# A decoder layer on one core: the output projection one step later, its low-part weights made earlier, and another order in attention

## The diff under test

The order in forgetting attention changes on three engines: on TensorE the pieces behind a unit come behind the scores and ahead of the flip for every unit; on VectorE the first half of `rope` follows the copies of the flipped output; on ScalarE the next unit's exponentials come ahead of the copies of a projection. In the last pair's first unit one piece of the projection instead of four stands ahead of the turn, and three behind it. The low parts of the output weights are made in forgetting attention as their high parts come, six by GpSimd and two by VectorE, instead of all eight by GpSimd in the mix stage, where TensorE's wait for them goes. The output projection, and the LayerNorm behind it, run one step further behind (`MIX` is 2 instead of 1), in one step more.

```diff
--- before.py
+++ after.py
@@ -60,9 +60,10 @@
     LAST_FOX_PROJECTED |= {3 * j + 1: (j, 0), 3 * j + 2: (j, 1)}
     LAST_FOX_TURNED[3 * j + 2] = j
     LAST_FOX_SECOND[3 * j + 3] = j
-LAST_FOX_SHARES[0] = (KD // 2, 0)
+LAST_FOX_SHARES[0] = (1, KD // 2 - 1)
 LAST_FOX_SHARES[3 * PAIRS] = (1, 0)
 OUT_CASTS = {11: (0, 1, 2), 12: (3, 4, 5), 13: (6,), 15: (7,)}
+OUT_LOW_BY_POOL = KD - 2
 X_GROUPS = ((0, 1), (1, 1), (2, 3), (5, 3))
 
 
@@ -102,12 +103,6 @@
     neg_sink: object
 
 
-def raw_output_weights(early):
-
-    at = [3 * KD * P + D_MODEL * c for c in range(6)] + [D_MODEL, 2 * D_MODEL]
-    return [early[:, first:first + D_MODEL] for first in at]
-
-
 def attention_phase(nc, x_t, w_fox, w_swa, w_skv, w_forget, b_forget, sinks, w_out, consts, mixed_t, wide, early,
                     x1_t, ident, iota, local):
 
@@ -126,7 +121,7 @@
         w_raw = flat(0, 3 * KD * P).rearrange("p (j c n) -> p j c n", j=3, c=KD)
         at = 3 * KD * P
         w_pair = flat(at, 6 * KD * P).bitcast(BF16).rearrange("p (k h j c n) -> p k h j c n", k=2, h=2, j=3, c=KD)
-        w_o_raw = raw_output_weights(early)
+        w_o_raw = [flat(at + D_MODEL * c, D_MODEL) for c in range(6)] + [flat(D_MODEL * c, D_MODEL) for c in (1, 2)]
         at += 6 * KD * P
         w_sq = flat(at, 2 * KD * P).bitcast(BF16).rearrange("p (k h c n) -> p k h c n", k=2, h=2, c=KD)
         at += 2 * KD * P
@@ -171,7 +166,7 @@
         p_psum = ctx.enter_context(nc.psum_tensor("p_psum", [P, 512], F32))
         s_flat = [s_psum[k][:, :, :].rearrange("p a b -> p (a b)") for k in range(2)]
 
-        w_o_in, w_o_hi = sem("w_o_in"), sem("w_o_hi")
+        w_o_in, w_o_hi, w_o_lo = sem("w_o_in"), sem("w_o_hi"), sem("w_o_lo")
         x_in = [sem(f"x_in{c}") for c in range(len(X_GROUPS))]
         w_first_in, const_in, w_pair_in = sem("w_first_in"), sem("const_in"), sem("w_pair_in")
         const_made = sem("const_made")
@@ -393,40 +388,31 @@
                     pe.wait_ge(out_scaled, UNITS * pair + u)
                     flip()
 
-                def project(pair, kp, last, first, end):
-
-                    if last:
-                        for piece in range(first, end):
-                            project_swa(piece // (2 * KD + 2), piece // (2 * KD + 2) % 2,
-                                        piece % (2 * KD + 2), piece % (2 * KD + 2) + 1)
-                    else:
-                        project_fox(pair + 1, 1 - kp, first, end)
-
                 def attend(pair, kp, last=False):
                     done = 0
                     for u in range(UNITS):
-                        ahead, behind = LAST_FOX_SHARES[u] if last else FOX_SHARES[u]
-                        project(pair, kp, last, done, done + ahead)
-                        done += ahead
-                        turn(pair, u)
-                        if u >= 1:
-                            values(pair, kp, u - 1)
-                        elif past(pair):
-                            values(pair - 1, 1 - kp, UNITS - 1)
-                        if last and u in LAST_FOX_TURNED:
-                            project(pair, kp, last, done, done + behind)
-                            done += behind
-                            behind = 0
-                        if u % 2 == 0 and u + 2 < UNITS:
-                            scores(pair, kp, u + 2)
-                        elif u % 2 == 0 and not last:
-                            scores(pair + 1, 1 - kp, 0)
+                        for part, pieces in enumerate(LAST_FOX_SHARES[u] if last else FOX_SHARES[u]):
+                            if last:
+                                for piece in range(done, done + pieces):
+                                    project_swa(piece // (2 * KD + 2), piece // (2 * KD + 2) % 2,
+                                                piece % (2 * KD + 2), piece % (2 * KD + 2) + 1)
+                            else:
+                                project_fox(pair + 1, 1 - kp, done, done + pieces)
+                            done += pieces
+                            if part == 0:
+                                turn(pair, u)
+                                if u >= 1:
+                                    values(pair, kp, u - 1)
+                                elif past(pair):
+                                    values(pair - 1, 1 - kp, UNITS - 1)
+                                if u % 2 == 0 and u + 2 < UNITS:
+                                    scores(pair, kp, u + 2)
+                                elif u % 2 == 0 and not last:
+                                    scores(pair + 1, 1 - kp, 0)
                         if u >= 2 and u % 2 == 0:
                             flip_fox(pair, u)
                         elif u == 0 and past(pair):
                             flip_fox(pair - 1, UNITS)
-                        project(pair, kp, last, done, done + behind)
-                        done += behind
                     if last:
                         values(pair, kp, UNITS - 1)
                         flip_fox(pair, UNITS)
@@ -519,6 +505,11 @@
                     dve.tensor_reduce(neg_max[:, u % PROBS, 0:1], probs[:, u % PROBS, 0:length], AX.X, ALU.max,
                                       negate=True).then_inc(max_done, 1)
 
+                def w_o_low(c):
+
+                    dve.wait_ge(w_o_hi, c + 1)
+                    dve.tensor_tensor(xt[:, 1, c], w_o_raw[c], xt[:, 0, c], ALU.subtract).then_inc(w_o_lo, 1)
+
                 def scale_out(pair, u):
                     hh, n = u % 2, UNITS * pair + u
                     cols = slice(HEAD_DIM * hh, HEAD_DIM * hh + HEAD_DIM)
@@ -541,15 +532,17 @@
                             scale_out(pair, u - 1)
                         elif past(pair):
                             scale_out(pair - 1, UNITS - 1)
-                        if last and u in LAST_FOX_TURNED:
-                            rope(LAST_FOX_TURNED[u], 0)
                         if u >= 2 and u % 2 == 0:
                             copy_flipped(pair, kp, (u - 2) // 2)
                         elif u == 0 and past(pair):
                             copy_flipped(pair - 1, 1 - kp, TILES - 1)
+                        if last and u in LAST_FOX_TURNED:
+                            rope(LAST_FOX_TURNED[u], 0)
                     if last:
                         scale_out(pair, UNITS - 1)
                         copy_flipped(pair, kp, TILES - 1)
+                        for c in range(OUT_LOW_BY_POOL, KD):
+                            w_o_low(c)
 
                 dve.wait_ge(bcast_copied, FOX_HEADS + 1)
                 bias_and_max(0, 0)
@@ -574,6 +567,10 @@
                     pool.tensor_copy(split[:, 0], raw_w).then_inc(pair_hi, 1)
                     pool.wait_ge(pair_hi, n + 1)
                     pool.tensor_tensor(split[:, 1], raw_w, split[:, 0], ALU.subtract).then_inc(pair_lo, 1)
+                for c in range(OUT_LOW_BY_POOL):
+                    pool.wait_ge(w_o_hi, c + 1)
+                    pool.tensor_tensor(xt[:, 1, c], w_o_raw[c], xt[:, 0, c], ALU.subtract).then_inc(w_o_lo, 1)
+
             @block.scalar
             def _(act):
                 def copy_chunk(pair, kp, chunk):
@@ -655,15 +652,15 @@
 
                 def attend(pair, kp, last=False):
                     for u in range(UNITS):
+                        if u + 1 < UNITS:
+                            exponentials(pair, u + 1)
+                        elif not last:
+                            exponentials(pair + 1, 0)
+                        if last and u in LAST_FOX_PROJECTED:
+                            copy_raw(*LAST_FOX_PROJECTED[u])
                         if not last and u in FOX_PROJECTED:
                             copy_chunk(pair + 1, 1 - kp, FOX_PROJECTED.index(u))
-                        if u + 1 < UNITS:
-                            exponentials(pair, u + 1)
-                        if last and u in LAST_FOX_PROJECTED:
-                            copy_raw(*LAST_FOX_PROJECTED[u])
                         copy_turned(pair, u)
-                        if u + 1 == UNITS and not last:
-                            exponentials(pair + 1, 0)
                         if last and u in OUT_CASTS:
                             if u == min(OUT_CASTS):
                                 act.wait_ge(chunk_done, (FOX_CHUNKS + SWA_CHUNKS) * PAIRS - 2)
@@ -712,7 +709,6 @@
         sum_step, inv_made, values_done, out_scaled = sem("sum_step"), sem("inv_made"), sem("values_done"), sem("out_scaled")
         out_turned, out_high, out_copied = sem("out_turned"), sem("out_high"), sem("out_copied")
         eps_set, mix_done, summed, stats_done = sem("eps_set"), sem("mix_done"), sem("summed"), sem("stats_done")
-        w_o_low = sem("w_o_low")
         moments_done, std_done, rstd_step = sem("moments_done"), sem("std_done"), sem("rstd_step")
         centred, x1_done, turned = sem("centred"), sem("x1_done"), sem("turned")
         x1_t_ready, hi_ready, lo_ready = sem("x1_t_ready"), sem("hi_ready"), sem("lo_ready")
```

(8 more changed lines are left out.)

## The program it belongs to

```python
proj = x @ w_in[l]
ff = proj[..., OFF_FF:OFF_SQ] + b_forget[l]
sq = rope(...); sk = rope(...)
...
fox_out = forgetting_attention(fq, fk, fv, ff)             # 8 heads x 64, causal, with a forget bias
swa_out = sliding_window_attention(sq, sk, sv, swa_sinks)  # 8 heads x 64, window 128, 2 key/value heads
mix = jnp.concatenate([fox_out, swa_out], axis=-1) @ w_out[l]
x = layer_norm(ALPHA * x + mix, ln1_g[l], ln1_b[l])
ffn = peer_ffn(x, w_query[l], sub_keys[l], expert_u[l], expert_v[l])   # top 16 of 128^2 experts, 8 heads
x = layer_norm(ALPHA * x + ffn, ln2_g[l], ln2_b[l])
```

## Where the time went without the edit

| | |
|---|---|
| time, median of 3 runs | 2814.72 us (2814.54 to 2815.24) |
| profiled execution | 2815.24 us, span 2813.1 us |
| TensorE matmul busy (share of the span) | 2601.9 us (92%) |
| VectorE busy | 2268.9 us (81%) |
| GpSimd busy | 1310.9 us (47%) |
| ScalarE busy | 921.4 us (33%) |
| chain that ended last | PE 54%, issue 8%, DVE 8%, POOL 4%, DMA 3%, ACT 1% |

### Profiler output for the unedited kernel

One profiled execution on the slowest core, in us unless ns is written; L12 is line 12 of the kernel. 1 busy time (PEld: TensorE's weight loads), 2 busy tenths in 40 slices (PEclk: granted clock), 3 DMA queues, 4 the chain that ended last, 5 costly groups with the idle time before them and its releaser, 6 DMA issues.

```text
span 2813.1 us, 47360 instructions
## 1 busy us (share of the span) xinstructions
PE 2601.9 (92%) x17459; PEld 1700.7 (60%) x17459; DVE 2268.9 (81%) x4534; ACT 921.4 (33%) x1606; POOL 1310.9 (47%) x869
## 2 busy tenths in 40 slices
PE   8999979999777746999999999999999999999996
PEld 3677645689767735665665665664664664665653
DVE  4244546658999997788988988889989989988988
ACT  3333335521135546332332232322322322332324
POOL 2110020010034441466666666666667667766762
PEclk9999989999889955999999999999999999999998
DMA  4000212320012245999999999999999999999995
GB/s 163 24 16 16 83 60 102 128 80 2 1 61 119 120 187 224 369 377 359 346 368 343 349 362 344 326 359 363 329 338 368 340 348 376 344 354 366 343 326 216
DMA packets 274155, 682.16 MB, mean 242 GB/s; under 512 B 29464, under 2 KB 111896, under 8 KB 269728
## 3 DMA queue, kind: packets, MB, share of 16 engines
q0 software_dynamic: 110592, 402.70, 38.6%
q1 hardware_dynamic: 163360, 276.73, 27.7%
HBM read 622.73 MB, written 56.62 MB: 241 GB/s over the span
## 4 chain that ended last, share of the span: by engine, by line
PE 54%; issue 8%; DVE 8%; POOL 4%; DMA 3%; ACT 1%; DVEq 0%; POOLq 0%; SPq 0%; ACTq 0%
PE h_psum L1999 27%; PE o_psum L2010 25%; POOL rt_hot L1288 3%; DMA early<-u_blocks 2%; PE r_t_psum L1124 2%; DVE rt_hot L1504 1%; DVE wide L1852 1%; DVE rt_hot L1494 1%; DVE rt_top_u L1339 1%; DVE rt_top L1337 0%; DVE rt_pos L1379 0%; DMA early<-v_blocks 0%; POOL rt_cand L1272 0%; DVE wide L1951 0%; DMA early<-u_rows,pick_index 0%
## 5 line engine op out<-in xcount | busy, mean ns | idle before, releaser
L1999 PE MATMUL h_psum<-early 128*128 128x384 bf16 (+1 forms) x6144 | 857.3, 300 | 7.9 <-DVE early L1818 4.6
L2010 PE MATMUL o_psum<-v_split,w_split 128*128 128x512 bf16 x3840 | 849.7, 379 | 2.9 <-DVE v_split L1825 1.7
L1999 PEld LDWEIGHTS h_psum<-early 128*128 128x128 bf16 x6144 | 601.6, 98 | 263.2 <-issue 10.3
L2010 PEld LDWEIGHTS o_psum<-v_split,w_split 128*128 128x128 bf16 x3840 | 375.6, 98 | 436.2 <-DVE v_split L1825 2.1
L1563 POOL DMA_INDIRECT early<-u_rows,pick_index x320 | 445.1, 1391 | 267.7 <-DVE dots L1848 188.6
L1563 POOL DMA_INDIRECT early<-v_blocks,pick_index x320 | 464.0, 1450 | 220.1 <-DVE wide L1852 133.6
L1852 DVE SCALAR_TENSOR_TENSOR wide<-early,dots,wide 128x1024 f32<-128x1024 f32 x320 | 406.8, 1282 | 38.3 <-DMA early<-v_blocks,pick_index 34.9
L1848 DVE CUSTOM_DVE_ANT_0 early<-early,wide 128x1024 f32<-128x1024 f32 x320 | 386.4, 1220 | 12.1 <-DMA early<-u_rows,pick_index 11.6
L1720 ACT ACTIVATE v_split<-early 128x512 bf16<-128x512 f32 x256 | 159.5, 624 | 333.0 <-PE o_psum L2010 287.9
L1712 ACT ACTIVATE act_out<-h_psum 128x384 f32<-128x384 f32 (+1 forms) x256 | 97.7, 433 | 476.2 <-PE h_psum L1999 475.0
L1124 PE MATMUL r_t_psum<-x_t,early 128*128 128x128 f32 (+1 forms) x1920 | 232.3, 282 | 0.0
(11 more groups left out here) (217 smaller groups left out, 2945.3 us busy)
## 6 DMA issues: line engine op xcount, KB each, us to landing
early<-u_blocks SPq DMA_DIRECT2D x128, 512.0 KB
early<-v_blocks SPq DMA_DIRECT2D x256, 256.0 KB
gates<-wide SPq DMA_DIRECT2D x20, 2048.0 KB, 6.4
gate<-gates SPq DMA_DIRECT2D x32, 1280.0 KB
early<-w_query SPq DMA_DIRECT2D x8, 1024.0 KB, 5.9
early<-w_fox SPq DMA_DIRECT2D x4, 1536.0 KB, 6.4
early<-u_rows,pick_index POOLq DMA_INDIRECT x320
early<-v_blocks,pick_index POOLq DMA_INDIRECT x320
```

The costliest lines, as they stand in the source:

```text
L1999: mm = pe.matmul(h_psum[:, half, 0:width * P], u_split[:, q % 2, part, c], xs[:, first:first + width, xpart, c, :], start=(c == 0 and part ...
L2010: mm = pe.matmul(o_psum[t][:, :], w_split[:, w_slot(r, q), part, t * P:(t + 1) * P], v_split[:, k, vpart], start=(q == 0 and part + vpart ...
```

## Measured

Run time went up by 0.76%.

The changed kernel took 2837.86 us (median of six runs, 2832.41 to 2838.83) against 2814.63 us: slower by 23.2 us, a ratio of 1.0076, 95% interval 1.0065 to 1.0087. Over all its fifteen runs its times fall in two groups: five from 2832.41 to 2833.11 us and eight from 2837.43 to 2838.83 us, with two between them. The profiled execution (2837.58 us) belongs to the upper group.

A forecast was written before the change was run, and what follows sets the result against it. TensorE was taken to set the pace in the attention stages; attention +2.1 us and mixing +2.5 us summed to +4.6 us (0.16%), giving 2819.3 us, between 2815.0 and 2823.5, with 0.55 for within 0.2%.

The forecast's parts named there:

- the price of the new orders in the first three pairs: Attention stages: work removed from VectorE, ScalarE or GpSimd is worth nothing unless TensorE waited for it; no cost term given.
- the first unit of the last pair: Last pair of forgetting attention: only one projection piece ahead of the first turn costs perhaps 0.4 us.
- The early low parts give "nothing": Moving the eight low-part subtractions forward into forgetting attention gives nothing, since TensorE shows no wait on GpSimd.
- the latency of a step: Mix stage, the step before the output projection starts: bound by latency, with TensorE idle 3.57 us.
- The later projection costs 2.5 us: Mix stage: 3.5 us more idle, displaced projection (2 x 1.46 us) alone at the end, one wait about 1 us shorter; +2.5 us.
- the added step without projection: Start of the mix stage: a second latency-bound step without projection adds about 3.5 us of TensorE idle.
- The order of the last pair: Last pair of forgetting attention: rotation products lose 1.4 us each at units 2 and 8, the flip gains 1.1 us.
- the flip wait of 1.12 us: Last pair, unit 6: the flip now stands behind four projection pieces, so its wait goes; 1.1 us gained.
- TensorE's wait for the normalised rows: Behind the last attention unit: a wait of about 1 us shrinks as the displaced projection runs there.
- The stage boundary: End of attention: the boundary costs 5.47 us and hides the two subtractions VectorE gets there.
- The clock: First projection matmuls, 0.48 us each against 0.24 later: lower clock for twelve more adds 2.9 us, giving 2822.2 us.

## Afterwards

### Why the prediction was wrong

The prediction forecast 2819.3 us and no measurable change; the kernel took 2837.86 us, 23.2 us more than before.

**The main cause.** Forgetting attention got 27.3 us longer, and the mix stage gave 3.3 us back. Of the 27.3 us, 15.4 us come from two orders that cost far less one by one: TensorE's flip behind the projection pieces in the first three pairs (alone 3.6 us), and ScalarE's exponentials ahead of the copies of a projection (alone 0.5 us); with both put into the kernel before it took 2829.79 us. Another 7.0 us come from the shares of the last pair's first unit, 3.1 us from GpSimd's subtractions beside VectorE's rotary products, and 1.6 us from the order of the last pair. The four sum to 27.1 us. Each was measured by a run of its own: the first, third and fourth part put alone into the kernel before, the share taken out of the changed kernel.

**The step that failed first: the price of the new orders in the first three pairs.** The prediction's sum has no term for them; its ground was that what is removed from an engine beside TensorE is worth only what TensorE waited for. That tells what can be gained; it doesn't tell what can be lost, since a new order makes waits that the old trace cannot list. The chain was there to be followed: flip, VectorE's copies, the next bias and maximum, the exponentials, the copy of the projection, TensorE. At unit 3 of the first pair in the kernel before, the maximum was done 0.9 us before the projection ended (110.5 and 111.4 us), so the slack for a later flip was under 1 us; in the changed kernel the flip comes 1.3 us later behind the scores, and with the exponentials in front of the copy TensorE waits 1.13 us. With both orders a pair takes 73.96 us instead of 68.74 us.

**The term that was mis-sized most: the first unit of the last pair.** The prediction put "perhaps 0.4 us", without a row, on one piece instead of four ahead of the first turn; with four put back, the first stage of the changed kernel was 7.0 us shorter. The copy of the turned block now stands behind the exponentials of 1,024 columns (it starts 4.4 us after its turn does, at 320.22 us, against 1.1 us in the kernel before), and one piece covers too little: TensorE waits 2.07 us. Its granted clock falls during the wait, from 1.00 to 0.50, the lower of its two levels (1.2 instead of 2.4 GHz), and the transposes, values and scores that follow take 8.8 us (1.94, 3.51, 3.36) instead of 4.7 us (1.06, 1.90, 1.77). So the slower products cost 4.1 us on top of the wait, and those behind them run at the lower clock too, until about 331 us. The Trainium skill, "TensorE: Matmul & The Clock Gate" (What's actually happening), says that TensorE's clock is gated by how busy the engine has been lately. This trace agrees, since the fall comes in the wait, and with four pieces ahead of the turn and no such wait the granted clock stayed at 1.00. Two things limit this price. The share was taken out of the changed kernel only; what one piece would cost with ScalarE's old order was not run, so part of the 7.0 us may belong to that new order. And 7.0 us is the price in one trace, of a run of 2837.58 us. Of the changed kernel's fifteen runs eight took 2837.43 us and more, two 2835.36 and 2835.70 us, and five 2832.41 to 2833.11 us; these five lie only about 2 us above the kernel with four pieces put back (2830.64 us).

**The early low parts give "nothing": wrong in both stages.** The prediction looked for a wait of TensorE on GpSimd and found none. But GpSimd's subtractions held up VectorE. In the mix stage of the kernel before, VectorE's operations on two columns:

```profile
407.07 0.49 DVE L892 TENSOR_TENSOR mx_neg_max<-mx_neg_max,neg_sink 128x2 f32<-128x2 f32 x1
407.60 2.04 DVE L894 TENSOR_TENSOR mx_sink_exp<-mx_neg_max,neg_sink 128x2 f32<-128x2 f32 x1
```

and in the changed kernel, without GpSimd:

```profile
434.38 0.16 DVE L886 TENSOR_TENSOR mx_neg_max<-mx_neg_max,neg_sink 128x2 f32<-128x2 f32 x1
434.57 0.16 DVE L888 TENSOR_TENSOR mx_sink_exp<-mx_neg_max,neg_sink 128x2 f32<-128x2 f32 x1
```

Both operands lie in SBUF there. The 2.04 us are nearly the length of one of GpSimd's subtractions (16.67 us for eight). Not every such operation is held: the one directly behind a held one, at 415.80 us, took 0.15 us while GpSimd was still at work. The 3.57 us of idle that the prediction took for the latency of a step were mostly this: they fall to 0.98 us. In forgetting attention the same subtractions stretch the rotary products (0.68 and 0.69 us to 2.21 and 2.50 us), and TensorE waits 3.09 us for the next bias. With the low parts and the later projection alone the kernel took 2814.14 us: attention 3.1 us longer, the mix stage 3.3 us shorter, no difference in sum. The Trainium skill, "SBUF — State Buffer" (SBUF: two separate sides), says that a VectorE operation with two SBUF inputs and a GpSimd operation that reads SBUF lock each other out for whole instructions. The traces agree, since the held operation takes about one subtraction's length and the rotary products with one operand in PSUM keep their 0.69 and 0.68 us beside them.

**The later projection costs 2.5 us: not seen.** The mix stage got 3.3 us shorter, not 2.5 us longer, and the added step without projection idles 0.98 us and not 3.5 us. What the later step costs by itself was not measured, as it was moved together with the low parts.

**What was right.** The order of the last pair, as a mechanism and as a number: the rotation products were estimated at 1.4 us each at two units and wait 1.31 us; the flip wait of 1.12 us goes. Estimated +1.7 us, measured +1.6 us with that order alone. TensorE's wait for the normalised rows behind the last attention unit was to shrink by about 1 us, and fell from 1.68 to 0.70 us. The stage boundary does hide VectorE's two subtractions (4.98 us with them, 4.98 to 5.47 us in the kernels without). The clock was named as the danger, but at the first projection products; these took 2.55 us for six against 2.35 us before, and the fall came at the first turn of the last pair instead.

**Left open.** Whether the clock falls in the five shorter runs of the changed kernel too is not known. Their mean granted clock is 0.956, that of the eight longer ones 0.9545; some 10 us at 0.50 instead of 1.00 would make 0.0018 of the whole, so the difference would fit a fall that is absent in the shorter ones, but these means are rounded to 0.001 and no trace of a shorter run was kept.

### What to carry to other kernels

When a change reorders work on engines beside the bottleneck, don't ask only which waits the old trace shows: follow each moved instruction from engine to engine until it comes back to the bottleneck, and compare the delay with the slack on that path, here under 1 us. Two orders that each use up some of the same slack have to be priced together, since what cost 3.6 us and 0.5 us alone cost 15.4 us together. An operation that takes several times as long as its like elsewhere (2.04 us on two columns) is itself held up, and the thing to look for is what another engine runs in the same stretch.

### What the runs showed of the hardware

In the one trace kept of it, a wait of 2.07 us, behind shorter ones of 0.94 and 1.09 us, brought TensorE about 10 us at the lower clock (from 320.8 us to 331 us) in a stretch that else ran at 1.00, so it cost more than 4 us beyond itself. GpSimd's subtractions of 128x1024 made VectorE's operations with two operands in SBUF take up to 2.05 us on two columns (0.16 us without GpSimd) and up to 2.50 us on 512 (0.69 us), though not each of them, and left one with an operand in PSUM as it was (0.68 us). The profile counts this as busy time of VectorE and not as idle time, so that VectorE's waits do not show it.
